# Level recurrence of a hybrid encoder trunk: half of the step differences on GpSimd, the widest level copies on ScalarE

## The chip, the cores and the metric

The kernel runs on one core of a Trainium2 chip. The metric is device time of one execution in microseconds (us); lower is better. The engines are TensorE (PE), VectorE (DVE), ScalarE (ACT), GpSimd (POOL) and SyncE (SP), which run their own instruction streams and meet at semaphores. TensorE's clock has two levels, 1.2 and 2.4 GHz; the profile shows the granted clock as a share of the higher one.

## The reference, cut to what matters

The program is a two-layer trunk over 528 positions (16 meta tokens and 512 frames) with 1024 features. Each layer has a gated linear recurrence beside a sparse attention, both from one input projection, and after them a routed expert stage. The change touches the recurrence:

```python
def step(S, xs):                      # per head, in chunks
    qb, kb, vb, gb = xs
    b = jnp.cumsum(gb, axis=2)        # log decay, summed along the positions
    inter = jnp.einsum('bhtd,bhde->bhte', qb * jnp.exp(b), S)
    diff = jnp.where(tri[None, None, :, :, None],
                     b[:, :, :, None, :] - b[:, :, None, :, :], -jnp.inf)
    A = jnp.einsum('bhtsd,bhsd->bhts', qb[:, :, :, None, :] * jnp.exp(diff), kb)
    intra = jnp.einsum('bhts,bhse->bhte', A, vb)
    S_new = (jnp.exp(b_last[:, :, 0, :])[..., None] * S
             + jnp.einsum('bhsd,bhse->bhde', kb * jnp.exp(b_last - b), vb))
    return S_new, inter + intra
```

`A[t, s]` is a product of a query at t and a key at s, each feature weighted by the decay between s and t.

## The kernel before, in words

Four heads of 128 features are held feature-major: 128 partitions are features, the free axis is positions, `hq`, `hk` and `hb` hold query, key and summed log decay. Heads go in pairs p = 0, 1. The matrix `A` is built by levels. Level 0 is the diagonal. Level l, from 1 to 7, splits the positions into blocks of 2^l, takes the sum of the log decay at the middle of each block, and forms two differences: for the second half of each block (the queries) `b - mid`, for the first half (the keys) `mid - b`. Their exponentials weigh the queries and the keys, and TensorE multiplies the halves. The two differences of a step write the two halves of one slot of `decay`, which has four slots used in turn. A step m = 7p + l - 1 runs from 0 to 13 (`STEPS` = 14), and passes through these instructions:

- VectorE, `differences(m)`: L1305 for the query halves, L1306 for the key halves; for m of 4 or more it first waits until the level of step m - 4 has left the slot.
- ScalarE, `level_exp(m)`: one exponential over the slot, L1855.
- VectorE, `products(m)`: L1312 for the queries, L1313 for the keys.
- TensorE, `level(p, l)`: small matmuls, L805 and L810 for levels below 6 (`INNER`), L817 for levels 6 and 7.
- VectorE, `take_level(p, l)`: out of PSUM. Levels below 6 by masked copies, L1323 and L1326; level 6 by two plain copies and level 7 by one, L1331.

The loop of VectorE follows `level_order()`: for a step m it issues `differences(m + 2)`, `products(m + 1)` and `take_level` of step m. ScalarE has `level_exp(m + 2)` at the same place. TensorE runs eight gate projections (`gate`, L748) before the levels and goes on with gate 8, which is ("gb", 4), as soon as the last level is done. PSUM is four slabs that the jobs take in turn; a job waits until the slab is freed.

Projections run in split precision: ScalarE makes a rounded high part of a weight quarter (`high_part`, L1729), GpSimd or VectorE subtracts it from the weight for the low part (`low_part`, L2048 on GpSimd, 128x1024 elements each), and TensorE uses both. The low parts of `gb1`, quarter q, are needed by gate 8 + q. On GpSimd they stand right behind those of `ga1`, and those of `hg` behind them.

Of the kernel before, what the change touches and what calls it, by code (L numbers as in the profile page):

```python
# [26 lines left out]
ALU = mybir.AluOpType  # L27
ACT = mybir.ActivationFunctionType
AX = mybir.AxisListType.X

P = 128
# [6 lines left out]
NT = 5  # L38
T0 = [0, 16, 144, 272, 400]
# [3 lines left out]
HH, HD = 4, 128  # L43
# [38 lines left out]
HP = HH // 2  # L82
STEPS = HP * (LEVELS - 1)
BLK = 32
NB = P // BLK
INNER = 6
# [20 lines left out]
def level_order():  # L107

    for m in range(HP * LEVELS):
        yield ("lv", m // LEVELS, m % LEVELS)  # L110
# [21 lines left out]
def plan_jobs():  # L132
# [50 lines left out]
JOBS, LAST = plan_jobs()  # L183
# [5 lines left out]

PER = dict(  # L190
    pe_done=NJ, dve=DVE_OPS, act=ACT_OPS, ss_ready=0, rms_ready=2 * NT, xn_ready=2 * NT, ksq_ready=1,
    kn_ready=1, rope_i=1, rope_a=1, gs0=48, gs1=48, gs2=32, gs3=64, ga_in0=64, ga_in1=64, gb_in=16, rs_ready=1, e_ready=HH, lnf_ready=HH, k_ready=HH, hk_ready=HH, f_done=HH, rel_used=32, d_ready=STEPS + HP, ex_ready=STEPS + 2 * HP, qe_ready=STEPS,
    qb_ready=HP, kw_ready=HP, sq_ready=HH, ya_ready=1, mx_ready=40, p_ready=40, pn_ready=40, pt_used=20, mg_ready=8,
    xw0=48, xw1=32, rt_ready=2, rt_exp=2, c_ready=1, ab_ready=1, idx_ready=1, base_ready=1, sct_ready=1, xg_clear=1, am2_ready=1,
    g_load=32, par_load=48, lb_ready=1, lb_ln=1, xg0=16 * NE // 2, xg1=16 * NE // 2, t_done=NE, x_ready=NE, g_done=NE,
# [66 lines left out]
def program(nc, a, out):  # L262
    _, sizes, _ = shape_constants()
    with ExitStack() as ctx:
        start = {}

        def sb(name, shape, dt=F32):
            start[name] = -(-nc.sbuf_base // 32) * 32
            return ctx.enter_context(nc.sbuf_tensor(name, shape, dt))
# [5 lines left out]
        sem = {n: ctx.enter_context(nc.semaphore(n)) for n in PER}  # L275
# [4 lines left out]
        h = sb("resid", [P, NT, D])  # L280
# [6 lines left out]
        AT = sb("AT", [P, HH, NT, P])  # L287
# [3 lines left out]
        diag = S0[:, :, :].rearrange("p h (j t) -> p h j t", t=BLK)  # L291
        ptb = sb("ptb", [P, 2, 1024])
        consts = sb("tables", [P, sum(sizes)])
        lvm = sb("masks_u8", [P, INNER, BLK], U8)
# [5 lines left out]
        hq, hk, hb = (r1[:, n * 2560:n * 2560 + HH * LT].rearrange("p (h t) -> p h t", h=HH) for n in range(3))  # L300
# [17 lines left out]
        decay = pr[:, :].rearrange("p (u h t) -> p u h t", u=4, h=2)  # L318
# [31 lines left out]
        def const(n):  # L350
# [3 lines left out]
        ident, ones, tri, rope_a, rope_i, io64, ioblk, ioe, descg, desce, kthr, tokid, halfid, reset = (  # L354
            const(n) for n in range(14))
        rope_a = rope_a.rearrange("p (a i d) -> p a i d", a=2, i=NT)
        rope_i = rope_i.rearrange("p (a i d) -> p a i d", a=2, i=NT)
# [86 lines left out]
        def first_tile(l):  # L444

            return int(2 ** l > TS[0])
# [20 lines left out]
        def job_slab(job):  # L467
            return slab(JOBS[job])
# [16 lines left out]
        def bc(ap, axis, n):  # L485

            ap = ap.unsqueeze(axis)
            shape = list(ap.shape)
            shape[axis] = n
            return ap.broadcast_to(shape)  # L490
# [4 lines left out]
        def settle(eng):  # L495


            eng.sem_inc(sem["settled"], 1)
# [609 lines left out]
        def _(dve):  # L1108
            V = nc.vector
            tt, ts, stt = V.tensor_tensor, V.tensor_scalar, V.scalar_tensor_tensor  # L1110
# [27 lines left out]
            for L in range(DEPTH):  # L1138
# [159 lines left out]
                def differences(m):  # L1298
                    p, l = m // 7, m % 7 + 1
                    half = 2 ** (l - 1)  # L1300
                    if m >= 4:
                        done(("lv", (m - 4) // 7, (m - 4) % 7 + 1))
                    b, e = split_pairs(hb[:, 2 * p:2 * p + 2, :], l), split_pairs(decay[:, m % 4, :, :], l)
                    mid = b[:, :, :, 0, half - 1:half].broadcast_to([P, 2, b.shape[2], half])
                    tt(e[:, :, :, 1, :], b[:, :, :, 1, :], mid, ALU.subtract)  # L1305
                    tt(e[:, :, :, 0, :], mid, b[:, :, :, 0, :], ALU.subtract).then_inc(sem["d_ready"], 1)  # L1306

                def products(m):
# [6 lines left out]
                def take_level(p, l):  # L1315
                    done(("lv", p, l))
                    if l > 0:
                        freed(("lv", p, l - 1))
                    settle(dve)
                    s = job_slab(("lv", p, l))  # L1320
                    n, hs = TS[0], slice(2 * p, 2 * p + 2)
                    if first_tile(l) == 0:
                        V.copy_predicated(AT[0:n, hs, 0, 0:n], bc(lvm[0:n, l, 0:n], 1, 2),  # L1323
                                          s[0:n, 2 * P:2 * P + 2 * n].rearrange("p (h t) -> p h t", h=2))
                    if l < INNER:
                        last = V.copy_predicated(diag[:, hs, :, :].rearrange("p h j t -> p (h j) t"), bc(lvm[:, l, :], 1, 2 * (NT - 1)),  # L1326
                                                 s[:, 0:2 * P].rearrange("p (j t) -> p j t", t=BLK))
                    else:
                        half = 2 ** (l - 1)
                        for r in range(0, P, 2 * half):  # L1330
                            last = V.tensor_copy(AT[r:r + half, hs, 1:, r + half:r + 2 * half],  # L1331
                                                 s[r:r + half, 0:2 * (NT - 1) * half].rearrange("p (h j t) -> p h j t", h=2, t=half))
                    last.then_inc(*free(("lv", p, l)))

                for i in range(1, NT):
# [38 lines left out]
                for _, a_, b_ in level_order():  # L1374
                    m = a_ * 7 + b_ - 1
                    if b_ > 0 and m + 2 < STEPS:
                        differences(m + 2)
                    if b_ > 0 and m + 1 < STEPS:
                        products(m + 1)
                    take_level(a_, b_)  # L1380
                for i in range(1, NT):
                    after(prev[i])
                    s_ = sc[0:TS[i], i, 4:4 + W[i]]
# [18 lines left out]
                for p in range(HP):  # L1402
                    q_, k_, b_ = (x[:, 2 * p:2 * p + 2, :] for x in (hq, hk, hb))
# [9 lines left out]
                for b in range(NB):  # L1413
                    r = BLK * b
                    last = V.tensor_copy(AT[r:r + BLK, :, 1:, r:r + BLK], diag[r:r + BLK, :, :, :])
# [4 lines left out]
                for j in range(NT - 1):  # L1420

                    done(("ot", j - 1) if j > 1 else ("su", j))
                    s = job_slab(("su", j))
                    if j == 0:
                        V.tensor_copy(S0[:, :, :].rearrange("p h e -> p (h e)"), s[:, 0:512]).then_inc(*free(("su", j)))
                    else:
                        freed(("su", j - 1))
                        for hd in range(HH):
                            last = stt(S[j % 2][:, hd, :], S[(j - 1) % 2][:, hd, :], hb[:, hd, T0[j + 1] - 1:T0[j + 1]], s[:, hd * P:(hd + 1) * P], ALU.mult, ALU.add)
# [65 lines left out]
                for c in range(8):  # L1495
# [3 lines left out]
                    x = osq[:, c, :] if c < 4 else sgb[:, c - 4, :]  # L1499
# [16 lines left out]
                for job in output_order():  # L1516
                    i = job[-1]
                    if job[0] == "wo":
                        n, half = TS[i], job[1]
# [36 lines left out]
                for c in range(2):  # L1556
                    last = tt(CC[:, c].rearrange("p i (g e) -> p i g e", g=NG), bc(goh, 3, EPG), bc(oh[:, c], 2, NG), ALU.mult)
# [8 lines left out]
                for c in range(2):  # L1566
                    last = tt(tmpC[:, c], CC[:, c], s_[:, 0:NT * NE].rearrange("p (i n) -> p i n", n=NE), ALU.mult)
# [95 lines left out]
            for i in range(NT):  # L1663
                n = TS[i]
# [9 lines left out]
        def _(act):  # L1674
            A = nc.scalar.activation
# [7 lines left out]
            for L in range(DEPTH):  # L1683
                n_ = [0]

                def at(name, k):
                    return sem[name], L * PER[name] + (START.get(name, 0) + k)
# [62 lines left out]
                for name, c0, n in (("k3", 1024, 40), ("k2", 512, 512), ("k1", 0, 512)):  # L1750
# [10 lines left out]
                    if name == "k2":  # L1761
                        done(("k3t", 0))
                        for i in range(NT):
                            last = A(qtok[0:TS[i], i, 1024:1064], job_slab(("k3t", 0))[0:TS[i], i * 40:(i + 1) * 40], ACT.Copy)
# [86 lines left out]

                def level_exp(m):
                    act.wait_ge(*at("d_ready", m + 1))
                    e = decay[:, m % 4, :, T0[first_tile(m % 7 + 1)]:]
                    A(e, e, ACT.Exp).then_inc(sem["ex_ready"], 1)  # L1855

                level_exp(0)
                level_exp(1)
                for _, a_, b_ in level_order():
                    m = a_ * 7 + b_ - 1  # L1860
                    if b_ > 0 and m + 2 < STEPS:
                        level_exp(m + 2)
                for p in range(HP):
                    hs = slice(2 * p, 2 * p + 2)
                    act.wait_ge(*at("d_ready", STEPS + p + 1))
                    A(hb[:, hs, :], hb[:, hs, :], ACT.Exp).then_inc(sem["ex_ready"], 1)
                    A(decay[:, p, :, :], decay[:, p, :, :], ACT.Exp).then_inc(sem["ex_ready"], 1)
# [46 lines left out]
                for n0 in range(2 * NT):  # L1914
                    i, g = n0 // 2, n0 % 2
                    n = TS[i]
# [5 lines left out]
                    for k in range(i + 1):  # L1922
                        m = PTS.index((i, g, k))
                        done(("pt", i, g, k))
                        if m >= 4:
                            b = PTS[m - 4]
# [96 lines left out]
            for i in range(NT):  # L2023
                n = TS[i]
# [7 lines left out]
        def _(pool):  # L2032
            G = nc.gpsimd
# [5 lines left out]
            for L in range(DEPTH):  # L2039
                def at(name, k):  # L2040
                    return sem[name], L * PER[name] + (START.get(name, 0) + k)

                def low_part(name, q):

                    pool.wait_ge(*at("part_high", UNITS[name, q] + 1))
                    w, high, low = parts(name)
                    cols = quarter(name, q)
                    G.tensor_tensor(low[:, :, cols], w[:, :, cols], high[:, :, cols].bitcast(F32), ALU.subtract).then_inc(  # L2048
                        sem["low_p"], 1)
# [12 lines left out]
                        G.memset(S0[:, :, :], 0.0).then_inc(sem["at_clear"], 1)  # L2062


                for name in ("gb1", "hg"):
                    for q in range(4):
                        low_part(name, q)
                for q in range(2):
                    low_part("gb0", q)

# [105 lines left out]
```

## Time and profile before

| what | value |
|---|---|
| median of 3 runs | 1796.52 us (1796.31 to 1799.19) |
| the profiled execution: its own time | 1805.67 us |
| its span, first to last instruction | 1803.7 us |
| TensorE busy | 1494.0 us, 83% |
| VectorE busy | 709.9 us, 39% |
| ScalarE busy | 576.0 us, 32% |
| GpSimd busy | 344.6 us, 19% |
| mean granted clock of TensorE | 0.899 |

A share is an average over stages with different limits: the recurrence's levels are one stage of some 40 us in each layer. Busy time doesn't tell whether an engine works or waits inside an instruction: an instruction that is held up after its start shows as a longer one.

### The profile page before, as it was taken

The numbers are of one execution on the slowest core, as the hardware profiler recorded it, in microseconds if no ns is written. First come the engines' busy times: TensorE is split into PE (matmuls) and PEld (weight loads), VectorE is DVE, ScalarE is ACT, GpSimd is POOL, SyncE is SP. The second block draws the span as 40 slices with busy tenths as digits, with TensorE's granted clock in tenths as the row PEclk, the third lists the DMA queues.
The fourth block names the chain that finished last, engine by engine and source line by source line (L and its number), as shares of the span: only waits on it lengthen the run. The fifth ranks groups of instructions, "written<-read, shape, count | busy, mean of one in ns | idle before, by whom it ended". The sixth has DMA issues, their size and how long they took to land.

```text
span 1803.7 us, 30290 instructions
## 1 busy us (share of the span) xinstructions
PE 1494.0 (83%) x11834; PEld 1163.7 (65%) x11834; DVE 709.9 (39%) x1730; ACT 576.0 (32%) x1030; POOL 344.6 (19%) x235
## 2 busy tenths in 40 slices
PE   2999975888998599988569998679799985999882
PEld 2878975876786455554358798669678664555551
DVE  5126979123452411111251299760354424111114
ACT  4334453245622111111243355332554221111112
POOL 3311240220120022222123023213003000322210
PEclk9998986988999789999879899779899996999996
DMA  4211240211160889999642022301114338999994
GB/s 175 95 47 48 94 142 3 71 47 65 47 235 25 337 322 389 383 393 390 252 169 81 16 92 80 111 20 54 60 65 141 129 118 338 383 379 393 395 387 168
DMA packets 91990, 321.95 MB, mean 178 GB/s; under 512 B 15376, under 2 KB 15760, under 8 KB 75232
## 3 DMA queue, kind: packets, MB, share of 16 engines
q1 hardware_dynamic: 75376, 289.46, 42.9%
q0 software_dynamic: 10240, 17.33, 2.9%
q10 hardware_dynamic: 6256, 13.51, 2.0%
q8 instruction: 82, 1.34, 0.3%
q14 instruction: 36, 0.29, 0.1%
HBM read 302.49 MB, written 34.01 MB: 187 GB/s over the span
## 4 chain that ended last, share of the span: by engine, by line
PE 54%; SPq 18%; DVE 13%; issue 8%; ACT 3%; DMA 3%; POOL 1%; DVEq 0%; ACTq 0%; POOLq 0%
PE ps L725 15%; PE ps L748 15%; SPq L550 10%; SPq L556 6%; PE ps L1017 5%; PE ps L735 3%; PE ps L958 3%; PE ps L1038 2%; PE ps L938 2%; DVE sc L1353 1%; PE ps L716 1%; DMA r<-w_expert_up 1%; PE ps L791 1%; PE ps L931 1%; PE ps L1006 1%
## 5 line engine op out<-in xcount | busy, mean ns | idle before, releaser
L748 PE MATMUL ps<-x_high,chunk_high_a 128*128 128x264 f32 x896 | 270.0, 301 | 15.5 <-POOL gate_up_low L2048 11.4
L748 PE MATMUL ps<-x_high,gate_up_low 128*128 128x264 f32 (+1 forms) x928 | 276.3, 298 | 0.0
L748 PE MATMUL ps<-x_low,chunk_high_a 128*128 128x264 f32 x896 | 265.8, 297 | 0.0
L2048 POOL TENSOR_TENSOR gate_up_low<-gu_ring,chunk_high_a 128x1024 fp32r<-128x1024 f32 x56 | 135.8, 2437 | 466.0 <-ACT chunk_high_a L1729 465.9
L748 PEld LDWEIGHTS ps<-x_high,chunk_high_a 128*128 128x128 f32 x896 | 180.8, 202 | 20.5 <-issue 20.0
L748 PEld LDWEIGHTS ps<-x_high,gate_up_low 128*128 128x128 f32 (+1 forms) x928 | 184.9, 199 | 0.6
L748 PEld LDWEIGHTS ps<-x_low,chunk_high_a 128*128 128x128 f32 x896 | 180.9, 202 | 0.0
L1632 DVE COPY r<-ps 128x512 f32<-128x512 f32 x64 | 44.2, 690 | 304.4 <-PE ps L1006 304.4
L2099 POOL DMA_INDIRECT r<-xrow,idx x64 | 61.3, 958 | 496.7 <-PE ps L1006 259.0
L725 PE MATMUL ps<-gate_up_low,x_high 128*128 128x512 f32 (+1 forms) x352 | 145.1, 412 | 0.0
L1975 ACT ACTIVATE r<-ps 128x256 f32<-128x256 f32 x64 | 24.5, 383 | 310.8 <-PE ps L1017 310.8
L2106 POOL DMA_INDIRECT yrow<-r,sct x64 | 64.6, 1009 | 150.8 <-ACT r L1986 148.9
L1729 ACT ACTIVATE chunk_high_a<-gu_ring 128x1024 fp32r<-128x1024 f32 x80 | 82.8, 1049 | 24.5 <-DMA gu_ring<-w_in 24.5
L1986 ACT ACTIVATE r<-ps 128x512 f32<-128x512 f32 x64 | 38.2, 597 | 163.8 <-PE ps L1038 163.8
L725 PE MATMUL ps<-chunk_high_a,x_high 128*128 128x512 f32 (+1 forms) x208 | 87.4, 420 | 2.3 <-issue 2.3
L1017 PE MATMUL ps<-gu_ring,r 128*64 128x256 f32 x640 | 78.3, 400 | 13.0 <-DMA gu_ring<-w_expert_up 11.7
L1462 DVE CUSTOM_DVE_ANT_0 pr<-ps,sc 16x16 f32<-16x16 f32 (+4 forms) x80 | 34.7, 434 | 138.1 <-PE ps L913 138.1
L2048 POOL TENSOR_TENSOR gate_up_low<-gu_ring,chunk_high_b 128x1024 fp32r<-128x1024 f32 x16 | 37.9, 2392 | 266.8 <-ACT chunk_high_b L1729 266.8
L698 PE MATMUL ps<-tables,pr 128*128 128x128 f32 (+1 forms) x160 | 28.7, 336 | 72.2 <-DVE pr L1183 42.2
L725 PEld LDWEIGHTS ps<-gate_up_low,x_high 128*128 128x128 f32 (+1 forms) x352 | 67.2, 191 | 18.0
L1006 PEld LDWEIGHTS ps<-tables,r 64*128 64x128 f32 x512 | 61.2, 200 | 26.6 <-issue 26.6
L698 PEld LDWEIGHTS ps<-tables,pr 128*128 128x128 f32 (+1 forms) x160 | 24.2, 205 | 77.7 <-issue 77.7
(334 smaller groups left out, 3002.9 us busy)
## 6 DMA issues: line engine op xcount, KB each, us to landing
gu_ring<-w_in SPq DMA_DIRECT2D x20, 2048.0 KB, 9.1
r<-w_expert_down SPq DMA_DIRECT2D x44, 512.0 KB, 20.4
gu_ring<-w_expert_gate SPq DMA_DIRECT2D x20, 1024.0 KB, 19.4
gu_ring<-w_expert_up SPq DMA_DIRECT2D x20, 1024.0 KB, 23.8
dn_ring<-w_expert_down SPq DMA_DIRECT2D x40, 512.0 KB, 19.0
expert<-w_expert_gate SPq DMA_DIRECT2D x12, 1024.0 KB, 18.0
expert<-w_expert_up SPq DMA_DIRECT2D x12, 1024.0 KB, 23.0
expert<-w_expert_down SPq DMA_DIRECT2D x24, 512.0 KB, 19.4
```

The costliest lines, as they stand in the source:

```text
L550: sp.dma_start(wgu[b][:, m, :, :], a[name][bass.ds((L * NE + e) * D, D), :].rearrange("(p c) f -> p c f", p=P)).then_inc(sem[f"wg{b}"], 16)
L556: sp.dma_start(wdn[b][j], a["w_expert_down"][bass.ds((L * NE + e) * FF + j * P, P), :]).then_inc(sem[f"wd{b}"], 16)
L725: last = mm(s[0:TS[i], 0:n], x[:, c, T0[i]:T0[i] + TS[i]], w[:, c, :], start=c == 0 and k == 0, stop=c == KC - 1 and k == 2)
L735: last = mm(o[:, lo:hi], lhs(c), rhs(c, lo, hi), start=c == 0, stop=c == nk - 1)
L748: last = mm(o[:, lo:hi], w[:, c, quarter(name, j)], x[:, c, lo:hi], start=c == 0 and k == 0, stop=c == KC - 1 and k == 2)
L958: last = mm(o[:, lo:hi], w[:, j, c * P:(c + 1) * P], y[:, j, lo:hi], start=j == 0 and k == 0, stop=j == 3 and k == 2)
L1006: last = tr(slab(0)[:, u * 512 + c * SLOTS:u * 512 + (c + 1) * SLOTS], xg[0:SLOTS, u, c:D:KC], ident[0:SLOTS, 0:SLOTS])
L1017: last = mm(slab(1)[m * SLOTS:(m + 1) * SLOTS, u * 512:u * 512 + FF], xT[:, u, c, :], wgu[b][:, m, c, :], start=c == 0, stop=c == KC - 1, ...
L1729: A(high[:, :, cols], w[:, :, cols], ACT.Copy).then_inc(sem["part_high"], 1)
L2048: G.tensor_tensor(low[:, :, cols], w[:, :, cols], high[:, :, cols].bitcast(F32), ALU.subtract).then_inc(sem["low_p"], 1)
L2099: pool.indirect_dma_start(xg[0:SLOTS, e % 2, :], None, xrow, bass.IndirectOffsetOnAxis(ap=idx[:, e:e + 1], axis=0), bounds_check=LT - 1, o ...
L2106: pool.indirect_dma_start(yrow, bass.IndirectOffsetOnAxis(ap=sct[:, e:e + 1], axis=0), ysb[:, e % 2, :], None, bounds_check=4 * LT - 1, oo ...
```

## The change

The query differences go to GpSimd, as `query_differences`, with a semaphore of their own, `dq_ready`, for which `level_exp` now waits beside `d_ready`. GpSimd's list becomes: the 14 query differences in order, with one low part of `gb1` behind each of the steps 2, 5, 8 and 11, then the low parts of `hg`. From step 4 on each query difference waits until TensorE is done with the level four steps earlier. The copies of levels 6 and 7 go to ScalarE, as `take_wide`, behind `level_exp(m + 2)` of the same step.

```diff
 # VectorE
-                    tt(e[:, :, :, 1, :], b[:, :, :, 1, :], mid, ALU.subtract)
                     tt(e[:, :, :, 0, :], mid, b[:, :, :, 0, :], ALU.subtract).then_inc(sem["d_ready"], 1)
...
-                    if l < INNER:
-                        last = V.copy_predicated(diag[:, hs, :, :].rearrange("p h j t -> p (h j) t"), bc(lvm[:, l, :], 1, 2 * (NT - 1)),
-                                                 s[:, 0:2 * P].rearrange("p (j t) -> p j t", t=BLK))
-                    else:
-                        half = 2 ** (l - 1)
-                        for r in range(0, P, 2 * half):
-                            last = V.tensor_copy(AT[r:r + half, hs, 1:, r + half:r + 2 * half],
-                                                 s[r:r + half, 0:2 * (NT - 1) * half].rearrange("p (h j t) -> p h j t", h=2, t=half))
+                    last = V.copy_predicated(diag[:, hs, :, :].rearrange("p h j t -> p (h j) t"), bc(lvm[:, l, :], 1, 2 * (NT - 1)),
+                                             s[:, 0:2 * P].rearrange("p (j t) -> p j t", t=BLK))
...
-                    take_level(a_, b_)
+                    if b_ < INNER:
+                        take_level(a_, b_)
 # ScalarE
                 def level_exp(m):
                     act.wait_ge(*at("d_ready", m + 1))
+                    act.wait_ge(*at("dq_ready", m + 1))
...
+                def take_wide(p, l):
+                    done(("lv", p, l))
+                    s, half, hs = job_slab(("lv", p, l)), 2 ** (l - 1), slice(2 * p, 2 * p + 2)
+                    for r in range(0, P, 2 * half):
+                        last = A(AT[r:r + half, hs, 1:, r + half:r + 2 * half],
+                                 s[r:r + half, 0:2 * (NT - 1) * half].rearrange("p (h j t) -> p h j t", h=2, t=half), ACT.Copy)
+                    last.then_inc(*free(("lv", p, l)))
...
                         level_exp(m + 2)
+                    if b_ >= INNER:
+                        take_wide(a_, b_)
 # GpSimd
-                for name in ("gb1", "hg"):
-                    for q in range(4):
-                        low_part(name, q)
+                def query_differences(m):
+                    p, l = m // 7, m % 7 + 1
+                    half = 2 ** (l - 1)
+                    if m >= 4:
+                        pool.wait_ge(*at("pe_done", JOBS["lv", (m - 4) // 7, (m - 4) % 7 + 1] + 1))
+                    t0 = T0[first_tile(l)]
+                    b, e = (x[:, :, t0:].rearrange("p h (n a t) -> p h n a t", a=2, t=half) for x in (hb[:, 2 * p:2 * p + 2, :], decay[:, m % 4, :, :]))
+                    mid = b[:, :, :, 0, half - 1:half].broadcast_to([P, 2, b.shape[2], half])
+                    G.tensor_tensor(e[:, :, :, 1, :], b[:, :, :, 1, :], mid, ALU.subtract).then_inc(sem["dq_ready"], 1)
+
+                pool.wait_ge(*at("f_done", HH))
+                pool.wait_ge(*at("hk_ready", HH))
+                for m in range(STEPS):
+                    query_differences(m)
+                    if m % 3 == 2 and m < 12:
+                        low_part("gb1", m // 3)
+                for q in range(4):
+                    low_part("hg", q)
```

## Rows read from the trace of the kernel before

**Rows 1.** Chain that ended last, 240 to 330 us: start, us, what

```profile
265.73 0.04 DVE pr L1312
...
304.60 1.94 PE ps L817 x16
306.54 13.24 PE ps L748 x96
```

**Rows 2.** The same chain in the second layer, 1130 to 1215 us

```profile
1149.83 0.04 DVE pr L1312
...
1188.78 1.94 PE ps L817 x16
```

**Rows 3.** VectorE's groups, 266 to 304.5 us: count, busy us, mean ns, idle before

```profile
L1312 DVE TENSOR_TENSOR pr<-r,pr 128x528 f32<-128x528 f32 (+1 forms) x14 | 9.6, 684 | 9.5 <-ACT pr L1855 9.5
...
L1305 DVE TENSOR_TENSOR pr<-r 128x528 f32<-128x528 f32 (+1 forms) x12 | 8.2, 682 | 0.0
```

**Rows 4.** Timeline of VectorE, first step of the loop: start, us, what

```profile
266.97 0.17 DVE L1323 COPY_PREDICATED AT<-masks_u,ps 16x32 f32<-16x32 uint8 x1
...
267.40 0.69 DVE L1305 TENSOR_TENSOR pr<-r 128x528 f32<-128x528 f32 x1
268.02 0.69 DVE L1306 TENSOR_TENSOR pr<-r 128x528 f32<-128x528 f32 x1
...
270.31 0.69 DVE L1305 TENSOR_TENSOR pr<-r 128x528 f32<-128x528 f32 x1
```

**Rows 5.** Timeline of VectorE, copies of levels 6 and 7, first pair

```profile
284.42 0.84 DVE L1331 COPY AT<-ps 32x256 f32<-32x256 f32 x2
285.29 0.71 DVE L1305 TENSOR_TENSOR pr<-r 128x528 f32<-128x528 f32 x1
...
287.89 0.68 DVE L1331 COPY AT<-ps 64x512 f32<-64x512 f32 x1
```

**Rows 6.** ScalarE's rows of lines L1975 and L1986: duration ns min/median/max

```profile
L1975 ACT ACTIVATE r<-ps x64: 383/383/384, 642.0 to 1767.6; 128x256 f32<-128x256 f32 x64
...
L1986 ACT ACTIVATE r<-ps x64: 597/597/598, 650.6 to 1772.7; 128x512 f32<-128x512 f32 x64
```

**Rows 7.** Timelines of ScalarE and TensorE inside the loop

```profile
274.84 1.06 ACT L1855 ACTIVATE pr<-pr 128x1024 f32<-128x1024 f32 x1 [2.11 <-DVE pr L1306]
...
281.86 1.07 PE L817 MATMUL ps<-pr 128*32 128x32 f32 x32 [1.75 <-DVE pr L1313]
```

**Rows 8.** Timeline of GpSimd, 195 to 400 us: start, us, what, idle before

```profile
230.67 2.80 POOL L2048 TENSOR_TENSOR gate_up_low<-gu_ring,chunk_high_a 128x1024 fp32r<-128x1024 f32 x1 [0.51 <-ACT chunk_high_a L1729]
...
249.18 5.23 POOL L2048 TENSOR_TENSOR gate_up_low<-gu_ring,chunk_high_a 128x1024 fp32r<-128x1024 f32 x2 [3.67 <-ACT chunk_high_a L1729]
...
263.38 2.34 POOL L2048 TENSOR_TENSOR gate_up_low<-gu_ring,chunk_high_a 128x1024 fp32r<-128x1024 f32 x1 [3.46 <-ACT chunk_high_a L1729]
316.95 2.66 POOL L2048 TENSOR_TENSOR gate_up_low<-gu_ring,chunk_high_a 128x1024 fp32r<-128x1024 f32 x1 [51.23 <-ACT chunk_high_a L1729]
```

**Rows 9.** Timeline of VectorE beside GpSimd's low parts, 228 to 266 us

```profile
231.27 2.76 DVE L1268 SCALAR_TENSOR_TENSOR pr<-pr 128x528 f32<-128x528 f32 x1
...
252.07 2.90 DVE L1306 TENSOR_TENSOR pr<-r 128x528 f32<-128x528 f32 x1
254.90 0.70 DVE L1305 TENSOR_TENSOR pr<-r 128x528 f32<-128x528 f32 x1
...
265.73 0.71 DVE L1312 TENSOR_TENSOR pr<-r,pr 128x528 f32<-128x528 f32 x1 [9.52 <-ACT pr L1855]
```

**Rows 10.** GpSimd's rows of lines L2074 and L2082: duration ns min/median/max

```profile
L2074 POOL TENSOR_TENSOR AT<-r x8: 1067/1067/1069, 371.1 to 1259.9; 128x528 f32<-128x528 f32 x8
...
L2082 POOL TENSOR_TENSOR y_dsa_low<-r,y_dsa_high x8: 1297/1310/1315, 491.8 to 1382.1; 128x528 fp32r<-128x528 f32 x8
```

**Rows 11.** Timelines of GpSimd and VectorE, 481 to 506 us

```profile
499.21 4.75 POOL L2048 TENSOR_TENSOR gate_up_low<-gu_ring,chunk_high_b 128x1024 fp32r<-128x1024 f32 x2
...
499.76 0.71 DVE L1448 TENSOR_TENSOR r<-ps,r 128x528 f32<-128x528 f32 x1 [2.85 <-PE ps L735]
```

More of the change, by code:

```diff
@@ L191 @@
     pe_done=NJ, dve=DVE_OPS, act=ACT_OPS, ss_ready=0, rms_ready=2 * NT, xn_ready=2 * NT, ksq_ready=1,
-    kn_ready=1, rope_i=1, rope_a=1, gs0=48, gs1=48, gs2=32, gs3=64, ga_in0=64, ga_in1=64, gb_in=16, rs_ready=1, e_ready=HH, lnf_ready=HH, k_ready=HH, hk_ready=HH, f_done=HH, rel_used=32, d_ready=STEPS + HP, ex_ready=STEPS + 2 * HP, qe_ready=STEPS,
+    kn_ready=1, rope_i=1, rope_a=1, gs0=48, gs1=48, gs2=32, gs3=64, ga_in0=64, ga_in1=64, gb_in=16, rs_ready=1, e_ready=HH, lnf_ready=HH, k_ready=HH, hk_ready=HH, f_done=HH, rel_used=32, d_ready=STEPS + HP, dq_ready=STEPS, ex_ready=STEPS + 2 * HP, qe_ready=STEPS,
     qb_ready=HP, kw_ready=HP, sq_ready=HH, ya_ready=1, mx_ready=40, p_ready=40, pn_ready=40, pt_used=20, mg_ready=8,
```

## The prediction

> **What bounds the kernel now.** I read the chain of work that ended last first, in the two stretches where the levels run. In the first layer it enters the loop with VectorE's first product at 265.73 us, stays on VectorE, with short visits to TensorE, until the last product releases the level at 304.60, and goes on with gate 8 on TensorE at 306.54 [rows 1]. The reader is to see one engine in nearly every link. From the first product to the last level's first matmul it takes 304.60 - 265.73 = 38.9 us, and 1188.78 - 1149.83 = 38.95 in the second layer [rows 2]. Next the groups of VectorE in this stretch: the 12 query differences and 14 of each product are instructions of 0.68 us with no idle before them but the 9.5 us ahead of the first product [rows 3]. So VectorE's own instructions set the pace: a step is 270.31 - 267.40 = 2.91 us, from one L1305 to the next [rows 4]. What follows is TensorE's, and starts when the last level is done, so a microsecond gained or lost in the loop goes to the end one to one; nothing runs on a schedule of its own that could take it up. Then the timeline of GpSimd: its last low part before the loop ends at 263.38 + 2.34 = 265.72, and the next starts at 316.95 [rows 8]. The loop runs today with GpSimd silent. The change ends that, so the last view is VectorE's timeline where GpSimd works.
>
> **What rows show of the two engines together.** GpSimd's low part of 230.67 ends at 233.47; VectorE's L1268, started at 231.27, lasts 2.76 us and ends at 234.03, 0.56 us behind it. The two low parts from 249.18 end at 254.41; the key difference L1306 of 252.07 lasts 2.90 us and ends at 254.97, again 0.56 behind, where its neighbour L1305 at 254.90 needs 0.70 [rows 8, 9]. So VectorE's instruction stands still for all but a little of GpSimd's: 2.90 - 0.70 = 2.20 us lost against a low part of 2.34. And GpSimd waits in turn: its 2.80 at 230.67 is 0.46 over 2.34, the remainder of a VectorE instruction. They alternate, one whole instruction each. These VectorE instructions read two operands in SBUF, as L1305, L1306, L1312 and L1313 do. One that reads PSUM and one SBUF operand, L1448 at 499.76, takes 0.71 amid low parts that run from 499.21 to 503.96 [rows 11]: not held up. The masked copies L1323 and L1326 (PSUM data, a mask in SBUF) are nearest to that row, so I let them run beside GpSimd.
>
> The Trainium skill says the same on "SBUF — State Buffer", section "Who interferes with whom": an exclusive lock for the whole instruction, between a GpSimd instruction that reads SBUF and a VectorE one with two SBUF inputs, one input at most being free of it. It speaks against this change; by this rule and by the rows the sum is one, and only for the masked copies, which no row shows beside GpSimd, does it decide anything: held up too they would add the 2.6 us named under the bounds.
>
> **What the change removes.** Per layer, in the loop: 12 query differences (m = 2 to 13; the first two lie in the 9.5 us ahead of the loop). One takes 268.02 - 267.40 = 0.62 us from start to start [rows 4]; 12 x 0.61 (half are 512 wide, 0.60) = 7.3. Level 6's copies of the first pair, 285.29 - 284.42 = 0.87, and level 7's, 0.68 [rows 5]: 1.55. The second pair's come behind the last product, beside TensorE's last level and gate 8, and are worth nothing. Removed: 8.9 us per layer.
>
> **What it adds.** On ScalarE, the wide copies: by its rows of PSUM copies two of 0.38 and one of 0.60 [rows 6]. ScalarE is idle 2.11 us before an exponential of 1.06 [rows 7], so 0.77 and 0.60 fit, at nothing; were that cover gone, a product would wait for up to 0.77 twice in a layer. The new wait for `dq_ready` has the next exponentials and wide copies queued behind it, and VectorE's products wait for those; it costs nothing as long as GpSimd leads. It does: step m + 4 is released when level m is done, some 1.1 us [rows 7] behind its products, two steps before its exponential is wanted. No DMA is moved; GpSimd issues none here.
>
> On GpSimd, 14 query differences of 128x528 or 128x512. The trace has two such instructions, 1.07 us for L2074, which reads one operand twice, and 1.31 for L2082, which reads two [rows 10]. A difference has two operands, so I take 1.31. Taking off the 0.14 by which a low part of 2.34 became a loss of 2.20, one costs VectorE 1.17 us. Steps 0 to 3 and the first low part (4 x 1.17 + 2.20 = 6.9) fall ahead of the loop, where VectorE selects or waits 9.52 us for the first exponential [rows 9]: nothing; if that cover is gone, 6.9. Steps 4 to 13 and three low parts fall inside, since each step waits for a level of the loop.
>
> Where inside? By hand from 265.73: products of step 0 to 266.97, copies of 0.43 (267.40 - 266.97, [rows 4]), key difference 2 to 268.02, and TensorE's level of step 0 done at about 268.4. Now GpSimd may start step 4, asks during VectorE's query product, gets its turn at about 268.7 and holds the key product until 269.9. The next level done falls at the same place, as VectorE's instructions decide when: a step is 2.91 - 0.62 + 1.17 = 3.46 us. A low part comes one VectorE instruction later, behind the key product, so the copies (0.43) run beside it: 2.20 - 0.43 = 1.77 lost.
>
> | per layer | us |
> |---|---|
> | removed from VectorE in the loop | -8.9 |
> | 10 query differences x 1.17 | +11.7 |
> | 3 low parts x 1.77 | +5.3 |
> | sum | +8.1 |
>
> Two layers: +16.2 us. Against the profiled execution's own time, 1805.67 (its span 1803.7 and 2.0 around it), that makes 1821.9. The runs' median is 1796.52, 9.1 us below that execution; I carry the difference over: 1812.7 us, said as 1812.5.
>
> What GpSimd's instruction costs is the one price that could be read elsewhere. The row for two operands gives 1.31 us. The Trainium skill, "GPSIMD Engine Reference", section "Performance versus the Vector engine", has 4497 ns for an addition of 2048 elements; scaled to 528 that is an estimate of 1.16 us, by which the loss would be 1.02, the sum 1.5 us less per layer, and the time 1809.7. I stay with the row.
>
> **Bounds.** Cheaper: a difference costs as L2074, 1.07, a loss of 0.93: 9.3 + 5.3 - 8.9 = 5.7 per layer, 1807.9. Cheaper still if eight of the ten (the steps with masked copies) also ran beside 0.43 us of copies: 2.3 per layer, 1801. Dearer: at levels 1 to 3 the operands are runs of 1, 2 and 4 elements with gaps as long. VectorE doesn't mind, and no row shows GpSimd on such runs; from below they cost no more than whole rows, from above as if the gaps were read too, a loss of 2.20 as for 1024 elements. Three such steps are in the loop (m = 7, 8, 9): 3 x 1.03 = 3.1 per layer, 1818.9. If the masked copies were held up beside the low parts as well, 3 x 0.43 = 1.3 per layer: 1821.5. I take neither, L2048's own rows of 128 with gaps being no dearer per element (2.34 / 1024) than L2082's whole ones (1.31 / 528).
>
> **Rivals.**
> 1. *GpSimd works beside VectorE.* The differences, fp32 to fp32, hold nobody up. Then 8.9 us per layer are gained: 1778.7. For it: only low parts, which write another type, were seen to hold VectorE up. Against it: what was held up were the very lines L1305 and L1306 and their like, and waits go by who reads. It turns to a gain where an operation of GpSimd costs VectorE less than 8.9 / 17.0 = 52% of what I charge.
> 2. *GpSimd falls where VectorE isn't on the port.* Its turns move beside the masked copies: 1801 to 1808. For it: 0.43 us per step are there. Against it: a level is done while a product runs, not while a copy does.
> 3. *Short runs are dear on GpSimd*: 1816 to 1822. For it: nothing in the trace is like them. Against it: the per-element prices above.
> 4. *ScalarE becomes the bound*: exponential and wide copies, 1.06 + 0.77 = 1.83, still under the 1.86 of VectorE's three instructions in such a step, so I give it no time of its own.
>
> **How the numbers follow.** The sum has a chance of 0.72 and its own range from 1808 to 1817; rival 2 has 0.10, rival 3 has 0.10, rival 1 has 0.06, and 0.02 are for what I don't see. The range from 1800 to 1822 holds the first three. A measurement here tells 0.2%, 3.6 us, from no change. Faster by more: rival 1 and half the rest, 0.07. Within: the low end of rival 2, 0.05. Slower: 0.88.
>
> **What the profile after would show.** Right: from the first product to the last level's first matmul 47 us instead of 38.9, VectorE's L1313 or its neighbours at 1.8 us and more where GpSimd's differences run, key differences near 2.5 behind a low part, GpSimd's differences near 1.3 us, L1323 and L1326 unchanged, ScalarE never the last release. Wrong: L1312 and L1313 all at 0.69 (rival 1), GpSimd's rows beside copies alone (rival 2), differences of over 2 us at levels 1 to 3 (rival 3). A wrong time with right rows would mean that TensorE or ScalarE took up the delay behind the loop.

## The result and the profile after

The changed kernel is slower: ratio to the kernel before 1.0057, 95% interval 1.0039 to 1.0074 (1811.74 us, median of 6 runs, against 1798.07, median of 6 of the kernel before). On 1798 us the ratio is 10 us, 7 to 13; the two medians lie 13.7 us apart, and 19 later runs of the kernel before, median 1801.02, would make it 10.7. The forecast was 1812.5 us, +16.2 against a median of 1796.5: the direction, the mechanism and the range held, but the sum was too large by some 5 us, as the loops below show. That the time itself came within 1 us of the forecast is partly luck: the sum was too large, and the kernel before was slower beside the changed one than in the three runs from which the sum started.

The chain that ended last, first layer, changed kernel (start, us, what); the lines have moved: L1311 and L1312 are the products now, L1305 the key difference, L1322 and L1324 the masked copies, L2080 GpSimd's query difference, L2054 its low part.

```profile
262.46 0.04 DVE pr L1311
...
306.95 1.94 PE ps L817 x16
308.89 13.63 PE ps L748 x96
```

The same chain in the second layer:

```profile
1150.24 0.04 DVE pr L1311
...
1195.03 1.94 PE ps L817 x16
```

From the first product to the last level's first matmul 306.95 - 262.46 = 44.5 us, where it was 38.9 [rows 1] and 47 was forecast; in the second layer 1195.03 - 1150.24 = 44.8 against 38.95 [rows 2]. That is +5.6 and +5.8, 11.5 us in all, and within the interval the whole loss. The gates behind the loop cost about as before, 13.63 us against 13.24.

Timeline of GpSimd in the changed kernel's loop (idle time before in brackets):

```profile
265.24 1.79 POOL L2080 TENSOR_TENSOR pr<-r 128x512 f32<-128x512 f32 x1 [14.82 <-PE ps L810]
269.46 1.07 POOL L2080 TENSOR_TENSOR pr<-r 128x512 f32<-128x512 f32 x1 [2.42 <-PE ps L810]
270.49 2.79 POOL L2054 TENSOR_TENSOR gate_up_low<-gu_ring,chunk_high_a 128x1024 fp32r<-128x1024 f32 x1
273.24 1.53 POOL L2080 TENSOR_TENSOR pr<-r 128x512 f32<-128x512 f32 x1
...
278.89 1.08 POOL L2080 TENSOR_TENSOR pr<-r 128x528 f32<-128x528 f32 x1 [0.40 <-PE ps L810]
...
284.56 1.42 POOL L2080 TENSOR_TENSOR pr<-r 128x528 f32<-128x528 f32 x1 [1.85 <-PE ps L817]
288.69 1.18 POOL L2080 TENSOR_TENSOR pr<-r 128x528 f32<-128x528 f32 x1 [2.72 <-PE ps L817]
```

Timeline of VectorE beside it:

```profile
265.37 0.69 DVE L1312 TENSOR_TENSOR pr<-r,pr 128x528 f32<-128x528 f32 x1
265.99 0.17 DVE L1322 COPY_PREDICATED AT<-masks_u,ps 16x32 f32<-16x32 uint8 x1
266.09 0.43 DVE L1324 COPY_PREDICATED S<-masks_u,ps 128x256 f32<-128x256 uint8 x1
266.42 1.18 DVE L1305 TENSOR_TENSOR pr<-r 128x528 f32<-128x528 f32 x1
...
269.56 0.18 DVE L1322 COPY_PREDICATED AT<-masks_u,ps 16x32 f32<-16x32 uint8 x1 [0.72 <-PE ps L810]
269.66 0.43 DVE L1324 COPY_PREDICATED S<-masks_u,ps 128x256 f32<-128x256 uint8 x1
270.00 1.08 DVE L1305 TENSOR_TENSOR pr<-r 128x512 f32<-128x512 f32 x1
271.00 2.85 DVE L1311 TENSOR_TENSOR pr<-r,pr 128x528 f32<-128x528 f32 x1
273.77 1.56 DVE L1312 TENSOR_TENSOR pr<-r,pr 128x528 f32<-128x528 f32 x1
...
284.74 1.79 DVE L1312 TENSOR_TENSOR pr<-r,pr 128x512 f32<-128x512 f32 x1
...
289.94 0.18 DVE L1322 COPY_PREDICATED AT<-masks_u,ps 16x32 f32<-16x32 uint8 x1 [1.55 <-PE ps L810]
```

The reader is to see three things. First, the pairs. GpSimd's low part of 270.49 ends at 273.28, and VectorE's query product of 271.00, 2.85 us long, ends at 273.85, 0.57 behind it: the same 0.56 as in [rows 9]. The next difference, asked for at 273.24, holds the key product to 1.56. Second, the masked copies keep 0.17 and 0.43 us although the difference of 265.24 is under way beside them (it ends at 267.03, and the L1305 behind the copies at 267.60). The Trainium skill, "SBUF — State Buffer", section "Who interferes with whom", says so of instructions with at most one SBUF input; the trace agrees. Third, VectorE now waits for TensorE, 0.72 and 1.55 us, where in the kernel before it waited 0.24 at one masked copy:

```profile
273.10 0.18 DVE L1323 COPY_PREDICATED AT<-masks_u,ps 16x32 f32<-16x32 uint8 x1 [0.24 <-PE ps L810]
```

What GpSimd took from VectorE in the first layer's loop, each instruction's excess over its usual 0.69 or 0.67: for the ten differences 0.49, 0.41, 0.87, 0.45, 0.88, 1.12, 0, 0.49, 0.88 and 0.44, which is 6.0; for the three low parts 2.16, 2.15 and 2.16, which is 6.5. With 2.0 more of idle time (2.3 us against some 0.3, the 0.24 and the small gaps at the wide copies) and 8.9 removed: 6.0 + 6.5 + 2.0 - 8.9 = 5.6, the growth of the loop.

ScalarE's wide copies, from its timeline in the changed kernel, take no longer than the 0.77 and 0.60 us that the prediction took for them:

```profile
285.24 0.74 ACT L1859 ACTIVATE AT<-ps 32x256 f32<-32x256 f32 x2
...
288.65 0.59 ACT L1859 ACTIVATE AT<-ps 64x512 f32<-64x512 f32 x1 [0.39 <-PE ps L817]
```

### The profile page after: what moved, and what is told of

Same layout as the page of the kernel before. It is cut to its first block, busy times and chain, and to the rows that moved or that the text cites. A ratio compares the mean times of both kernels' runs of the same rounds, so it can differ in the third digit from the quotient of the medians.

```text
span 1808.6 us, 30312 instructions
## 1 busy us (share of the span) xinstructions
PE 1485.0 (82%) x11834; PEld 1157.8 (64%) x11834; DVE 707.8 (39%) x1690; ACT 581.7 (32%) x1042; POOL 386.5 (21%) x263
## 4 chain that ended last, share of the span: by engine, by line
PE 56%; SPq 15%; DVE 13%; issue 8%; DMA 3%; ACT 3%; POOL 1%; DVEq 0%; ACTq 0%; POOLq 0%
PE ps L748 14%; PE ps L725 14%; SPq L550 9%; PE ps L1017 6%; SPq L556 6%; PE ps L1038 3%; PE ps L735 3%; PE ps L958 3%; PE ps L938 2%; PE ps L1006 2%; DVE pr L1312 1%; DVE sc L1346 1%; PE ps L716 1%; DMA r<-w_expert_up 1%; DVE pr L1311 1%
## 5 line engine op out<-in xcount | busy, mean ns | idle before, releaser
L2054 POOL TENSOR_TENSOR gate_up_low<-gu_ring,chunk_high_a 128x1024 fp32r<-128x1024 f32 x56 | 137.2, 2460 | 374.0 <-ACT chunk_high_a L1723 374.0
L2054 POOL TENSOR_TENSOR gate_up_low<-gu_ring,chunk_high_b 128x1024 fp32r<-128x1024 f32 x16 | 38.0, 2394 | 267.5 <-ACT chunk_high_b L1723 267.5
```

## The experiments

Loops are from VectorE's first product to the last level's first matmul, first layer unless said, each from one profiled execution; the two layers of one execution agree within 0.7 us, where the times of one kernel's runs lie up to some 10 us apart.

**The low parts out of the loop.** The changed kernel with this list on GpSimd:

```diff
-                for m in range(STEPS):
-                    query_differences(m)
-                    if m % 3 == 2 and m < 12:
-                        low_part("gb1", m // 3)
+                for m in range(4):
+                    query_differences(m)
+                for q in range(4):
+                    low_part("gb1", q)
+                for m in range(4, STEPS):
+                    query_differences(m)
```

> The changed kernel with all four low parts of gb1 on GpSimd moved between query differences 3 and 4, so that they end before the loop; nothing else. Theory 'port' (an instruction of GpSimd that reads SBUF holds up VectorE's instructions with two SBUF operands for its length, one at a time): the three low parts held VectorE up for 2.16 + 2.15 + 2.16 = 6.5 us in the loop of the first layer, so the loop goes from 44.5 to 38.0 us, close to the 38.9 of the kernel before; time within 0.2% of the kernel before. Rival 'lateness' (VectorE waits because GpSimd's differences come late behind the low parts): a smaller part of it comes back, since the differences keep their place behind the levels: 41 to 43 us.

Measured: loop 300.11 - 261.73 = 38.4 us (38.3 in the second layer), ratio to the kernel before 0.9986 (0.9972 to 1.0).

```profile
261.73 0.04 DVE pr L1311
...
300.11 1.94 PE ps L817 x16
```

The three low parts were worth 6.1 of the 6.5 us, which is more than the whole growth of the loop: with ten differences still on GpSimd inside it, this loop is no longer than that of the kernel before. This run alone doesn't tell the two theories apart, since the differences no longer come late behind a low part either; the next one does.

**As long on GpSimd, but writing only.** The kernel above with, in the same loop,

```diff
                 for m in range(4, STEPS):
                     query_differences(m)
+                    if m in (5, 8, 11):
+                        for c in range(2):
+                            G.memset(ptb[:, :, :] if c == 0 else ptb[:, 1, 512:1024], 0.0).then_inc(sem["scr"], 1)
+                            pool.wait_ge(*at("scr", 2 * (m // 3) - 1 + c))
```

> The kernel lows_ahead with a memset of some 2.3 us on GpSimd at each of the three places of the loop where the changed kernel has a low part: as long, but it writes SBUF without reading it. Port by reads: loop as in lows_ahead, 38.0 us, VectorE's instructions beside the memsets at their 0.7 us. Port by any access, or lateness of the differences: VectorE loses what it lost to the low parts, loop 44 to 45 us.

Measured, in one execution: loop 303.43 - 265.56 = 37.9 us (37.9 in the second layer). Its chain, and the timelines of GpSimd and of VectorE:

```profile
265.56 0.04 DVE pr L1311
...
303.43 1.94 PE ps L817 x16
```

```profile
274.05 2.39 POOL L2092 MEMSET ptb<- 128x2048 f32 x2
```

```profile
274.58 0.70 DVE L1311 TENSOR_TENSOR pr<-r,pr 128x528 f32<-128x528 f32 x1
275.20 0.70 DVE L1312 TENSOR_TENSOR pr<-r,pr 128x528 f32<-128x528 f32 x1
275.82 0.17 DVE L1322 COPY_PREDICATED AT<-masks_u,ps 16x32 f32<-16x32 uint8 x1
```

Both products run at 0.70 us inside the memsets' 2.39. So it isn't GpSimd's being busy, nor the lateness of the difference behind (which came 2.4 us later here as well). What a low part and a difference do and a memset doesn't is read SBUF, and of VectorE's instructions those with two SBUF operands stood still and the masked copies didn't; no run changes the reading alone. The Trainium skill, "SBUF — State Buffer", section "Who interferes with whom", has a VectorE instruction with two SBUF inputs contend with a GpSimd instruction that reads SBUF, and not with one that only writes it; the trace agrees.

**Each half alone.** Wide copies on ScalarE and nothing else, on the kernel before:

```diff
-                    take_level(a_, b_)
+                    if b_ < INNER:
+                        take_level(a_, b_)
 # ScalarE
+                    if b_ >= INNER:
+                        take_wide(a_, b_)
```

> The kernel before with nothing but the copies of levels 6 and 7 on ScalarE; differences and low parts as before. As the prediction summed it: 1.55 us per layer off VectorE, loop 38.9 to 37.3 us. Rival 'new wait' (read off the changed kernel's trace: VectorE stood 1.55 us before the masked copy of the second pair's level 0, since TensorE had not done it yet): most of it goes into that wait, loop 38 to 39 us, time the same.

Measured: loop 300.86 - 262.44 = 38.4 us, 0.45 off the 38.9 (0.37 off in the second layer); ratio 0.999 (0.9974 to 1.0006). And the changed kernel with those copies back on VectorE (`take_level` with both its branches, no `take_wide`):

> The changed kernel with the copies of levels 6 and 7 back on VectorE; differences and low parts as in the changed kernel. As the prediction summed it: 1.55 us per layer more than the changed kernel, loop 46.0 us. Rival 'new wait': the copies come back where VectorE stood waiting for TensorE, loop 44.5 to 45 us.

Measured: loop 310.74 - 265.69 = 45.05 us against 44.5 (second layer 1196.01 - 1151.29 = 44.7 against 44.8), one execution at 1813.6 us. Its VectorE, where the second pair begins:

```profile
289.88 0.84 DVE L1330 COPY AT<-ps 32x256 f32<-32x256 f32 x2
...
292.73 0.68 DVE L1330 COPY AT<-ps 64x512 f32<-64x512 f32 x1
293.72 0.18 DVE L1322 COPY_PREDICATED AT<-masks_u,ps 16x32 f32<-16x32 uint8 x1 [0.30 <-issue]
```

The copies take 1.55 us, and the wait before the next masked copy is 0.30 instead of 1.55: they had stood in a hole, a time in which VectorE would have waited for TensorE anyway. Moved away, they leave the hole. The slowdown belongs to the differences and the low parts alone.

**Closing the hole.** `lows_ahead`, with VectorE's copy of the second pair's level 0 one step later:

```diff
-                    if b_ < INNER:
+                    if b_ < INNER and (a_, b_) != (1, 0):
+                        if (a_, b_) == (1, 1):
+                            take_level(1, 0)
                         take_level(a_, b_)
```

> The kernel lows_ahead with VectorE's masked copy of the second pair's level 0 one step later, ahead of that of level 1; all differences of the queries stay on GpSimd. New wait: VectorE stood 1.56 us before that copy (first layer), so the loop goes from 38.4 to 36.8 us. Rival, that the wait only moves to the next step's copy: 38 us or more.

Measured, in one execution: loop 301.09 - 262.82 = 38.3 us in the first layer (38.4 in `lows_ahead`), 37.6 in the second (38.3): the forecast of 36.8 failed. The wait before that copy is gone, but not the time, as VectorE's timeline shows:

```profile
284.57 0.69 DVE L1305 TENSOR_TENSOR pr<-r 128x528 f32<-128x528 f32 x1
285.19 1.70 DVE L1311 TENSOR_TENSOR pr<-r,pr 128x528 f32<-128x528 f32 x1
286.81 1.61 DVE L1312 TENSOR_TENSOR pr<-r,pr 128x528 f32<-128x528 f32 x1
```

The hole was where one of GpSimd's differences ran for nothing. Filled with products, they are held up by 1.0 and 0.9 us: both theories of that expectation missed that GpSimd had been using it.

**The differences one against the other.** Like the last, with the query differences of steps 4 to 13 on VectorE and only the first four on GpSimd, ahead of the loop:

```diff
 # VectorE
+                    if m >= 4:
+                        tt(e[:, :, :, 1, :], b[:, :, :, 1, :], mid, ALU.subtract)
                     tt(e[:, :, :, 0, :], mid, b[:, :, :, 0, :], ALU.subtract).then_inc(sem["d_ready"], 1)
 # GpSimd
+                for m in range(4):
+                    query_differences(m)
+                for name in ("gb1", "hg"):
+                    for q in range(4):
+                        low_part(name, q)
```

> The kernel lows_ahead_take_late with only the query differences of steps 0 to 3 on GpSimd, ahead of the loop, and those of steps 4 to 13 back on VectorE, so that GpSimd is silent in the loop. Theory port: ten differences on GpSimd cost VectorE 6.0 us in the changed kernel's first layer, ten on VectorE cost 10 x 0.61 = 6.1, so the loop is the same within 0.7 us: 36 to 37 us, and the time 0.2 to 0.35% under the kernel before. Rival, that GpSimd's differences were nearly free once the low parts were gone: the loop gets 3 us or more longer than that of lows_ahead_take_late.

Measured: loop 302.97 - 265.63 = 37.3 us, 37.6 in the second layer; ratio 0.9992 (0.9978 to 1.0006). Against `lows_ahead_take_late` that is 0.9 us less in the one layer and 0.1 in the other. Ten differences on GpSimd cost VectorE at least as much as doing them itself: the excess of its instructions, added up as above, is 7.5 us in `lows_ahead_take_late` and was 6.0 in the changed kernel, against 6.1. The loops are 1.5 and 1.4 us shorter than those of the kernel before, but still longer than the 36 to 37 us expected, and the gain expected in the time doesn't show clear of the noise. One reason is that VectorE stands 1.31 us for TensorE in step 2,

```profile
272.82 0.18 DVE L1324 COPY_PREDICATED AT<-masks_u,ps 16x32 f32<-16x32 uint8 x1 [1.31 <-PE ps L810]
```

where it stood 0.24 in the kernel before.

**The wait ahead of the loop.** In all these kernels VectorE waits some 9 to 12 us for the first exponential, since ScalarE takes it behind all eight gates. Two kernels put the first four steps there; the differences of this one are all on VectorE:

```diff
 # VectorE
-                differences(0)
-                differences(1)
-                products(0)
+                for m in range(4):
+                    differences(m)
+                for m in range(4):
+                    products(m)
...
-                    if b_ > 0 and m + 2 < STEPS:
-                        differences(m + 2)
-                    if b_ > 0 and m + 1 < STEPS:
-                        products(m + 1)
+                    if b_ > 0 and 4 <= m + 3 < STEPS:
+                        differences(m + 3)
+                    if b_ > 0 and 4 <= m + 2 < STEPS:
+                        products(m + 2)
 # ScalarE
                 for n in range(8):
+                    if n == 7:
+                        for m in range(4):
+                            level_exp(m)
                     gate_out(n)
...
-                    if b_ > 0 and m + 2 < STEPS:
-                        level_exp(m + 2)
+                    if b_ > 0 and 4 <= m + 3 < STEPS:
+                        level_exp(m + 3)
```

> All differences on VectorE, wide copies on ScalarE, the copy of the second pair's level 0 late; differences, exponentials and products of steps 0 to 3 ahead of the loop, in the time in which VectorE of the kernel before waits 9.5 us for the first exponential (ScalarE takes the four exponentials ahead of its last gate of the eight; VectorE's loop then works three and two steps ahead instead of two and one). If VectorE's own instructions set the pace: 8 differences and products of the four steps less in the loop, from gate 7's end to gate 8's start 44.9 us becomes 34 to 38, time 0.8 to 1.2% under the kernel before. Rival, that the wait for the first exponential is needed and the work only moves: 43 us or more, time within 0.3%.

Measured: 1781.98 us, ratio 0.9906 (0.9887 to 0.9924). From gate 7's end to gate 8's start 296.22 - 258.99 = 37.2 us, in the kernel before 306.47 - 261.59 = 44.9 (second layer 37.1 against 45.0). The second kernel has the four query differences on GpSimd, as in `four_ahead`, and the exponentials at `n == 6`:

> As four_steps_early, with the query differences of steps 0 to 3 on GpSimd ahead of its low parts of gb1, and the four exponentials one gate earlier on ScalarE. There GpSimd's differences run beside VectorE's selection, which reads one operand and isn't held up: from gate 7's end to gate 8's start 32 to 35 us, time 1.0 to 1.4% under the kernel before, and not over four_steps_early. Rival: the exponentials wait for VectorE's key differences behind GpSimd's low parts and nothing is won over four_steps_early.

Measured: 1782.94 us, ratio 0.99 (0.9884 to 0.9917), 294.65 - 257.80 = 36.9 us between the gates (36.4 in the second layer), where 32 to 35 were expected. That is 0.3 and 0.7 us less than in the kernel above, and the time is no better: so the rival's outcome, though the time lies at the edge of what was expected. What was saved ahead of the loop, TensorE gave back for the most part: VectorE's fourth pair of products ends 0.7 us behind gate 7's end instead of 4.7, but at the third masked copy only 0.4 us of that is left (265.40 - 257.80 against 266.99 - 258.99). From the timelines of TensorE and VectorE in this kernel:

```profile
264.91 0.32 PE L810 MATMUL ps<-pr 128*32 128x32 f32 x2 [4.96 <-issue]
```

```profile
265.40 0.18 DVE L1324 COPY_PREDICATED AT<-masks_u,ps 16x32 f32<-16x32 uint8 x1 [1.38 <-PE ps L810]
```

TensorE stood 4.96 us in the middle of a level, with no semaphore shown to wait for (`issue`), and VectorE's third masked copy waited 1.38 us for that level. Two low parts of GpSimd also fell into this loop, from 258.33 to 263.47, and held VectorE up; that is hidden in the same stretch, since the copy waited for TensorE all the same. Both kernels beat the two that were compared; the gain is that of the wait used, not of GpSimd.

## Why the prediction was right, and where its sizes were off

**What bounds.** VectorE's own instructions in the loop, one to one to the end: held. The loops grew by 11.5 us, the time by 10 (7 to 13).

**The two engines take turns.** Held, and shown from both sides: reading low parts hold VectorE up by 2.15 us each, memsets of the same length by nothing. Rival 1 is out.

**"A difference has two operands, so I take 1.31."** Wrong row. A difference that nobody holds up takes 1.07 us (269.46, 278.89 above), L2074's price, not L2082's, at level 6 with its runs of 32 (269.46) as at level 2 with its runs of 2 (278.89). Rival 3 is out. With 1.07 the prediction's own cheaper bound was 5.7 us per layer; 5.6 and 5.8 were measured, but this near a match is partly luck, as three more terms were off and cancel.

**"Holds the key product."** Less than half the time. At 265.24 GpSimd asks during the query product, and the key product goes first: the difference ends at 267.03, so its 1.07 us began at about 265.96. It then runs beside the masked copies and holds only what is left, 0.49 of L1305. Six of the ten fall so, or in a wait, at 0 to 0.49 us; four hold a product for 0.87 to 1.12, that of 284.56 among them, which also asked during a query product; what decides the turn is not shown. So ten cost 6.0 where I charged 11.7: rival 2's place, for five of them.

**"The copies (0.43) run beside" a low part.** No: all three low parts fall on a product, right behind a difference that two times of three has the copies beside it. Each costs 2.15 us and not 1.77. Three cost 6.5, charged 5.3.

**Removed 8.9.** The instructions are gone, but most of the 1.55 of the wide copies turned into waiting before the second pair's level 0. `wide_only` shows 0.45 and 0.37 us for that half, `diffs_only` 0.56 and -0.1 (first and second layer). The step that failed is the 1.55 that level 6's and level 7's copies were to bring: I asked what releases TensorE, not what VectorE does next and on whom that waits.

**At nothing.** ScalarE's wide copies, the wait for `dq_ready` and the four steps ahead of the loop cost nothing, as said: no link of the chain in the loop is ScalarE's, and the first product comes 4.1 us behind gate 7's end in both kernels (262.46 - 258.32, 265.73 - 261.59).

Put together, the differences were nearly a draw, 6.0 us against the 7.3 that they took on VectorE, and the copies brought next to nothing: the loss in the loop is that of the three low parts that were set among the differences, 6.5 us.

## What to carry to other kernels

Before handing an elementwise piece to GpSimd, look in the trace for a VectorE instruction with two SBUF operands that ran beside a reading GpSimd one: if it ends half a microsecond behind the other's end, the two engines take turns, and a piece that takes longer on GpSimd than on VectorE (1.07 us against 0.62 here) brings little or nothing however idle GpSimd looks. Look also at what GpSimd is to do between the pieces: here that, the low parts, was the loss. Work for GpSimd belongs where VectorE waits, or beside its instructions that read one SBUF operand. And work taken off the bounding engine counts only up to the next thing that engine waits for; the 9 us in which it waited ahead of the loop were worth more than all that was moved inside.

## What the runs showed of the hardware that was not expected

TensorE stands in the middle of runs of small matmuls with no semaphore shown to wait for: 1.33 us in the kernel before, 1.69 in the changed one, 3.92 and 4.96 where five levels follow one another at once (each from TensorE's timeline, first layer). From the timeline of the kernel before:

```profile
272.60 0.31 PE L810 MATMUL ps<-pr 128*32 128x32 f32 x2 [1.33 <-issue]
```

The ten kernels' traces have 24 such stands of more than 1 us in the loops, and each ends 2.25 to 2.75 us after a packet has started on the DMA queue that the profile calls `instruction`; not every such packet has a stand behind it. In the kernel before it is the one of 270.15, here in the DMA queues from 270 to 271 us (packets, MB, share of 16 engines):

```profile
q8 instruction: 1, 0.02, 6.6%
```

So it may be its own next instructions that TensorE waits for. No run tried it; it is the next thing in the way of the faster kernels.

GpSimd's subtraction of 128x528 took 1.07 us in the query differences, which write fp32, and 1.31 in L2082, which writes fp32r [rows 10], both from two operands, of one tensor in the differences and of two tensors in L2082; whether the output's type makes the difference was not tried by itself.
